# Output projections of a four-layer hybrid backbone: every lower half of the weight split made by VectorE instead of GpSimd

## The chip, the cores and the metric

The kernel runs on one core of one Trainium2 chip. The metric is the device time of the whole program in microseconds (us). One execution of each kernel is recorded by the hardware profiler; its rows are what the text quotes. Engines are named as in the profile: PE is TensorE (PEld its weight loads), DVE is VectorE, ACT is ScalarE, POOL is GpSimd, SP is the engine that issues the weight loads.

## What is computed

One inference step through four layers, on 128 context tokens and 256 latent tokens of width 2048. Layers 0 and 3 mix tokens by latent attention, layer 1 by a state-space scan with a gated linear unit, layer 2 by gated linear attention. The reference, cut to what matters here:

```python
for l in range(DEPTH):
    shift, scale, gate = split(silu(c) @ ada_w[l] + ada_b[l])      # for c_ctx and for c
    h = rms_norm(x, norm_pre[l]) * (1 + scale) + shift
    o = mixer(h)                       # attention, state space, or linear attention
    out = o @ w_out                    # the output projection: 384 x 2048 by 2048 x 2048
    x = x + gate * rms_norm(out, norm_post[l])
```

All inputs are float32. The kernel keeps that precision by splitting each operand of a large product into an upper half (rounded to the fast float32 format of PE) and a lower half (what is left), and adding three products: upper by upper, upper by lower, lower by upper.

## The kernel before

**Chunks.** Every weight matrix is streamed from memory in chunks of 128 x 2048 words (1 MB). An output projection `out0` to `out3` is 16 chunks: 4 groups of 512 output columns, each of 4 chunks along the 2048 inputs. Here the chunks of a projection are counted 0 to 15; chunk n is step n mod 4 of group n div 4. A chunk goes through four engines:

- SP loads it into one of four slots of `raw` (`load_chunk`, L327). The slot must have been released by what was loaded into it four loads earlier: for a weight chunk by its `lo_ready`, for a chunk of modulation weights by its sums (`ada_summed`).
- ACT copies it into `w_hi` (L588); it needs the chunk's landing and that PE has done with chunk n-2, since `w_hi` and `w_lo` have two slots.
- DVE (L604) or POOL (L596) makes the lower half `w_lo` = `raw` - `w_hi` and counts `lo_ready`. `by_pool(n)` says which of the two: POOL makes chunks 3 to 15 of `out0` and `out1` and 4 to 15 of `out2`; besides these, 7 chunks of `gate0` and 14 of `glu1`. DVE makes all of `out3`.
- PE multiplies (`tile_sums`, L373): three tiles of tokens, 12 matmuls each, 36 for a chunk, after waiting for `lo_ready`.

**What else DVE does there.** In the first three layers, an output projection carries the modulation of a later layer: four groups of `ada_w`, 64 steps (`dve_ada_step`), each of two SCALAR_TENSOR_TENSOR with an accumulator read (L500), in sets of four steps for each 1 MB of `raw`. Chunks 1 to 12 have five steps each, chunk 13 has four. Nothing on PE waits for these sums until the end of chunk 14 (L463). When a group of columns is complete, ACT squares its three tiles (L1204) and DVE multiplies them by the gate (L1420, three instructions); after group 2 two small ones follow (L1435, L1437).

**The order on DVE** is the program order of `stream`, which runs over the steps and in each makes chunk n+1 before the steps that belong to chunk n, with one step of the latter ahead of it where the set of four was begun earlier (`early`):

```python
for a, k in steps[:early]:
    dve_ada_step(a, k)
...
    if not (eng == "dve" and by_pool(chunk(name, g, s))):
        split_chunk(eng, name, g, s)
...
for a, k in steps[early:]:
    dve_ada_step(a, k)
```

**The order on POOL** is `fetch_x`: it broadcasts rows for the sums and the gates, and then alternates between `pool_splits` and the three DMAs that bring x back for the residual sum (L2081, placed behind chunks 7, 9 and 11), and ends with the rest of its splits in `pool_program`.

Of the kernel before, what the change touches and what calls it, by code (L numbers as in the profile page):

```python
# [42 lines left out]
X_BACK = (8, 10, 12)  # L43
# [137 lines left out]
def build(nc, ins, outs, consts, layers=range(DEPTH)):  # L181
    ctx = ExitStack()
    with ctx:
# [3 lines left out]
        def sem(name):  # L187
            return ctx.enter_context(nc.semaphore(name))
# [62 lines left out]
        lo_ready = sem("lo_ready")  # L251
# [34 lines left out]
        def chunk(name, g, s):  # L286

            return DENSE[name, g, s]
# [135 lines left out]
        def set_taken(f):  # L424

            return ADA_TENSOR + len(ADA_READ) + 2 * f + 1
# [89 lines left out]
        def pool_silu(pool, r):  # L516

            c0, c1, _, _ = SETS[[f for f in SILU_PLACED if SILU_PLACED[f] == r][0]][2]
            to = view(c0, 2, c1 - c0)[:, :, 0:GC]
            for q in range(4):  # L520
                nc.gpsimd.dma_start(to[32 * q:32 * q + 32, :, :],
                                    silu_dram[:, q * GC:(q + 1) * GC].unsqueeze(0).broadcast_to([32, 2, GC])).then_inc(silu_in, 16)
# [84 lines left out]
        def by_pool(n):  # L607

            name, g, s = dense[n] if n >= 0 else ("", 0, 0)
            first, end = {"gate0": (3, 10), "out0": (3, 16), "glu1": (2, 16), "out1": (3, 16), "out2": (4, 16)}.get(name, (99, 99))  # L610
            return first <= 4 * g + s < end

        def pool_splits(name, first, end):
            for n in range(first, end):
                split_chunk("pool", name, n // 4, n % 4)

        def split_next(eng, name, g):

            n = chunk(name, g, chunks_of(name) - 1) + 1 if name else 0
            if n < len(dense) and not (eng == "dve" and by_pool(n)):  # L620
                split_chunk(eng, *dense[n])
# [45 lines left out]
        def h_quarter(name, q):  # L667

            return 4 * H_SETS.index(name) + q + 1
# [1379 lines left out]
        def parked(l):  # L2049

            return sum(1 for m in layers if m <= l)

        def park_x(pool, l):

            if l != layers[0]:
                pool.wait_ge(x_added, NT * (parked(l) - 1))
                if l != 2:
                    pool_silu(pool, {1: 2, 3: 6}[l])
                nc.gpsimd.dma_start(x_dram.rearrange("t p d -> p t d"), x).then_inc(x_saved, 16)
                pool.wait_ge(x_saved, 16 * (parked(l) - 1))  # L2060

        def fetch_x(pool, l):

            pool.wait_ge(h_lo_ready, h_quarter(f"mix{l}", 3))
            if l != layers[-1]:
                pool_silu(pool, (1, 4, 5)[l])
            pool_gates(pool, l)
            if l == 1:
                pool.wait_ge(ada_turned, set_taken(3))
            for t, n in enumerate(X_BACK):  # L2070
                if l != layers[-1]:
                    pool_splits(f"out{l}", X_BACK[t - 1] if t else 3 + (l == 2), n)
                else:
                    pool.wait_ge(lo_ready, chunk(f"out{l}", n // 4, n % 4) + 1)
                if l == layers[0]:
                    src = x_sample[:, t - 1, :] if t else x_prompt
                else:
                    src = x_dram[t]
                if t:
                    pool.wait_ge(x_back, 16 * (NT * (parked(l) - 1) + t))  # L2080
                nc.gpsimd.dma_start(x[:, t, :], src).then_inc(x_back, 16)  # L2081

        def pool_gates(pool, l):

            pool.wait_ge(gates_ready, 2 * parked(l))
            nc.gpsimd.dma_start(gates_dram[l].rearrange("c (k p) -> (c k) p", p=P), gate_rows).then_inc(gates_moved, 16)
            pool.wait_ge(gates_moved, 16 * (2 * parked(l) - 1))
            nc.gpsimd.dma_start(gate_bc, gates_dram[l].unsqueeze(0).broadcast_to([P, 2, D])).then_inc(gates_moved, 16)
# [92 lines left out]
        def pool_s5_rows(pool):  # L2181
            nc.gpsimd.dma_start(a_re, w["s5_a_re"].rearrange("b d (g h) n -> (b d g) (h n)", h=2)).then_inc(poles_in, 16)
            nc.gpsimd.dma_start(a_im, w["s5_a_im"].rearrange("b d (g h) n -> (b d g) (h n)", h=2)).then_inc(poles_in, 16)
            nc.gpsimd.dma_start(dt2, w["s5_log_dt"].rearrange("b d (g h) -> (b d g) h", h=2)).then_inc(poles_in, 16)
            for r, name in enumerate(("s5_c_re", "s5_c_im")):
                for d in range(2):
                    nc.gpsimd.dma_start(rowc[:, r, d, :, :], w[name][0, d].rearrange("(t g) p n -> (g p) t n", g=8))\
                        .then_inc(c_rows_in, 16)
            for r, name in enumerate(("s5_b_re", "s5_b_im")):
                nc.gpsimd.dma_start(rowb[:, r, :], w[name].rearrange("b d (g h) n p -> (b d g) (h n p)", h=2)).then_inc(b_rows_in, 16)  # L2190
# [370 lines left out]
        def pool_s5_slices(pool):  # L2561
            for eng in ("act", "dve"):
                pool.wait_ge(fill_taken[eng], FILL_TAKER.count(eng))
            chunk_landed(pool, "ada", ADA_START - 1, 3)
            pool_store_slices(0)
            pool_store_slices(1)
            slices_stored(pool, 0)
            pool_load_slice(0)
            pool_store_slices(2)
            slices_stored(pool, 1)  # L2570
            pool_store_slices(3)
            pool_load_slice(1)
            slices_stored(pool, 2)
            slices_stored(pool, 3)
# [487 lines left out]
        def pool_program(pool):  # L3062
            nc.gpsimd.memset(rows_v, 0.0).then_inc(zeroed, 1)
            pool.wait_ge(zeroed, 1)
            for name, src in (("c_ctx", w["c_ctx"].rearrange("(k p) -> k p", p=P)),
                              ("c", w["c"].rearrange("b (k p) -> (b k) p", p=P)),
                              ("ident", None),
                              ("b_glu", w["s5_b_glu"].rearrange("b (k p) -> (b k) p", p=P)),
                              ("d", w["s5_d"].rearrange("b (k p) -> (b k) p", p=P)),
                              ("norm_pre", w["norm_pre"].rearrange("l (k p) -> (l k) p", p=P)),  # L3070
                              ("norm_post", w["norm_post"].rearrange("l (k p) -> (l k) p", p=P)),
                              ("gla_b_g", w["gla_b_g"].rearrange("b d (k p) -> (b d k) p", p=P))):
                if name == "ident":
                    nc.gpsimd.dma_start(ident[:, :], consts["ident"]).then_inc(conditions_in, 16)
                else:
                    tile_, col = VEC[name]
                    nc.gpsimd.dma_start(rows_v[col:col + src.shape[0], tile_, :], src)\
                        .then_inc(conditions_in if name[0] == "c" else inputs_in, 16)
            for l in range(DEPTH):
                nc.gpsimd.dma_start(rows_v[(l % 2) * 64:(l % 2) * 64 + 48, 2 + l // 2, :],  # L3080
                                    w["ada_b"][l].rearrange("(j p) -> j p", p=P)).then_inc(inputs_in, 16)
            pool_s5_rows(pool)
            nc.gpsimd.dma_start(x[:, 0, :], x_prompt).then_inc(x_in, 16)
            nc.gpsimd.dma_start(x[:, 1:3, :], x_sample).then_inc(x_in, 16)
            pool.wait_ge(silu_ready, 2)
            nc.gpsimd.dma_start(silu_dram.rearrange("c (k p) -> (c k) p", p=P), silu_rows[0:32, :]).then_inc(silu_in, 16)
            pool.wait_ge(silu_in, 16)
            pool_s5_slices(pool)
            for l in layers:
                park_x(pool, l)  # L3090
                if l == 0:
                    pool_s5_prepare(pool)
                if l % 3 == 1:
                    pool_s5(pool, l)
                if l % 3 == 0:
                    pool_mla(pool, l)
                if l % 3 == 2:
                    pool_gla(pool, l)
                fetch_x(pool, l)
                if l != layers[-1]:  # L3100
                    pool_splits(f"out{l}", X_BACK[-1], 16)


        def pool_mla(pool, l):
# [77 lines left out]
        block.scalar(act_program)  # L3182
        block.vector(dve_program)
        block.gpsimd(pool_program)
        block.sync(sp_program)

# [23 lines left out]
```

## Time and profile before

| what | us |
|---|---|
| median of 3 runs (lowest, highest) | 3020.0 (3011.46, 3020.93) |
| the profiled execution | 3019.38 |
| its span in the profile | 3017.6 |
| PE busy in the span | 2881.3 (95%) |
| DVE busy | 1950.7 (65%) |
| ACT busy | 1062.6 (35%) |
| POOL busy | 515.9 (17%) |

The span is what the trace covers, from the first instruction to the last; the execution's own time is 1.8 us longer. Matmuls overlap, so that the busy time of PE says only that it had work; a wait of PE shows as idle time in front of a matmul, in square brackets in the timeline, with what released it.

### The profile page before, as it was taken

To read this page: it belongs to the slowest core of one execution; us is meant where nothing else is said; L and a number is where in the kernel's file an instruction comes from. 1 tells how busy PE (TensorE), PEld (TensorE's weight loads), DVE (VectorE), ACT (ScalarE), POOL (GpSimd) and SP (SyncE) were. 2 spreads that over 40 slices of the span, in tenths; PEclk is the share of its full clock that TensorE was granted. 3 is DMA by queue.
4 is the path that set the end of the run, shared out by engine and by line. 5 is a ranking of instruction groups with operands and counts; after the bars stand their busy time and mean duration, and the time that the engine had idled before them with its cause. 6 is when DMAs were issued, how large, how long until landed. Compare 5 with 4: busy or idle time off the path is not lost.

```text
span 3017.6 us, 46347 instructions
## 1 busy us (share of the span) xinstructions
PE 2881.3 (95%) x18667; PEld 2536.6 (84%) x18667; DVE 1950.7 (65%) x4035; ACT 1062.6 (35%) x1500; POOL 515.9 (17%) x435
## 2 busy tenths in 40 slices
PE   5789999999999999889998999999999999999998
PEld 2578889987778999879987887988878999997877
DVE  4489896764586765658786684755487774245543
ACT  1444443233424223233424344234324223323332
POOL 2034432300152110004453000000053000000000
PEclk7899999999999999899999999999999999999999
DMA  9989996731286898696686443653386665431133
GB/s 375 348 298 363 352 352 218 260 117 57 73 325 229 229 255 292 243 345 221 250 329 229 152 154 113 220 198 112 122 328 217 227 207 176 130 98 56 53 131 139
DMA packets 244550, 648.13 MB, mean 215 GB/s; under 512 B 22768, under 2 KB 56272, under 8 KB 218864
## 3 DMA queue, kind: packets, MB, share of 16 engines
q1 hardware_dynamic: 215184, 524.58, 49.9%
q0 software_dynamic: 29152, 120.59, 11.1%
q8 instruction: 147, 2.41, 0.3%
q14 instruction: 67, 0.55, 0.1%
HBM read 573.07 MB, written 71.97 MB: 214 GB/s over the span
## 4 chain that ended last, share of the span: by engine, by line
PE 80%; DMA 8%; DVE 6%; ACT 2%; DVEq 1%; issue 1%; POOL 1%; ACTq 1%; SPq 0%; POOLq 0%
PE bank L369 39%; PE bank L373 21%; DMA raw<-in_ada_w 3%; PE bank L1061 3%; PE bank L1055 3%; PE bank L1076 2%; DMA raw<-in_mla_w_in 2%; PE bank L1102 1%; PE bank L1080 1%; DMA s_in_dram<-arena 1%; PE bank L1714 1%; PE bank L436 1%; DVE w_lo L604 1%; ACT hT_hi L677 1%; DMA s_slices_dram<-scratch 1%; PE bank L2818 1%
## 5 line engine op out<-in xcount | busy, mean ns | idle before, releaser
L588 ACT ACTIVATE w_hi<-raw 128x2048 fp32r<-128x2048 f32 (+2 forms) x349 | 519.7, 1507 | 1137.4 <-PE bank L369 590.4
L369 PE MATMUL bank<-hT_hi,w_hi 128*128 128x384 f32 x2592 | 878.2, 339 | 9.5 <-ACT scratch L1179 6.2
L369 PE MATMUL bank<-hT_lo,w_hi 128*128 128x384 f32 x2592 | 868.8, 335 | 0.0
L369 PE MATMUL bank<-hT_hi,w_lo 128*128 128x384 f32 x2592 | 868.7, 335 | 0.0
L604 DVE TENSOR_TENSOR w_lo<-raw,w_hi 128x2048 fp32r<-128x2048 f32 (+2 forms) x290 | 481.8, 1680 | 426.4 <-ACTq L589 422.9
L369 PEld LDWEIGHTS bank<-hT_hi,w_hi 128*128 128x128 f32 x2592 | 488.9, 189 | 23.5 <-issue 17.5
L369 PEld LDWEIGHTS bank<-hT_lo,w_hi 128*128 128x128 f32 x2592 | 488.6, 189 | 0.3
L369 PEld LDWEIGHTS bank<-hT_hi,w_lo 128*128 128x128 f32 x2592 | 488.4, 188 | 0.0
L373 PE MATMUL bank<-w_hi,hT_hi 128*128 128x512 f32 x1056 | 415.9, 394 | 13.2 <-DVEq L605 8.8
L373 PE MATMUL bank<-w_hi,hT_lo 128*128 128x512 f32 x1056 | 412.8, 391 | 0.0
L373 PE MATMUL bank<-w_lo,hT_hi 128*128 128x512 f32 x1056 | 412.7, 391 | 0.0
L500 DVE SCALAR_TENSOR_TENSOR arena<-raw,bank 128x512 f32<-128x512 f32 x512 | 350.0, 684 | 59.8 <-DMA raw<-in_ada_rows 44.5
L500 DVE SCALAR_TENSOR_TENSOR raw<-raw,bank 128x512 f32<-128x512 f32 x512 | 339.6, 682 | 5.9 <-issue 0.4
L596 POOL TENSOR_TENSOR w_lo<-raw,w_hi 128x2048 fp32r<-128x2048 f32 x59 | 272.4, 4618 | 252.5 <-ACTq L589 248.9
L684 ACT ACTIVATE arena<-bank 128x512 f32<-128x512 f32 (+5 forms) x298 | 152.1, 529 | 358.2 <-PE bank L436 63.8
L373 PEld LDWEIGHTS bank<-w_hi,hT_hi 128*128 128x128 f32 x1056 | 199.3, 189 | 58.2 <-DVEq L605 10.9
L373 PEld LDWEIGHTS bank<-w_hi,hT_lo 128*128 128x128 f32 x1056 | 199.1, 189 | 41.7
L373 PEld LDWEIGHTS bank<-w_lo,hT_hi 128*128 128x128 f32 x1056 | 199.4, 189 | 40.9
L2426 DVE TENSOR_TENSOR arena<-arena 128x896 f32<-128x896 f32 (+1 forms) x128 | 139.6, 1152 | 5.4 <-issue 4.0
L436 PE MATMUL bank<-raw,silu_pad 128*32 128x512 f32 x512 | 75.0, 665 | 31.9 <-DMA raw<-in_ada_w 31.2
L1061 PE MATMUL bank<-w_hi,hT_hi 128*128 128x256 f32 x512 | 99.3, 288 | 0.0
L2599 POOL DMA_DIRECT2D s_k_dram<-arena x128 | 76.5, 605 | 132.0 <-DVE arena L2471 124.0
(351 smaller groups left out, 2859.5 us busy)
## 6 DMA issues: line engine op xcount, KB each, us to landing
raw<-in_ada_rows SPq DMA_DIRECT2D x128, 1024.0 KB, 6.2
raw<-in_ada_w SPq DMA_DIRECT2D x64, 1024.0 KB, 9.1
raw<-in_mla_w_in SPq DMA_DIRECT2D x64, 768.0 KB, 7.6
raw<-in_gla_w_in SPq DMA_DIRECT2D x48, 1024.0 KB, 5.2
raw<-in_mla_w_in SPq DMA_DIRECT2D x40, 1024.0 KB, 5.3
raw<-in_mla_w_out SPq DMA_DIRECT2D x32, 1024.0 KB, 5.2
raw<-in_s_w_in SPq DMA_DIRECT2D x32, 1024.0 KB, 8.6
s_out_dram<-arena POOLq DMA_DIRECT2D x32, 512.0 KB, 6.2
```

Of the source, the lines that this page charges most:

```text
L369: mm = nc.tensor.matmul(banks[m][0:width, 0:TOK], wp[:, k, at:at + width], hp[:, kt, :], start=(first and n == 0), stop=(last and n == 2))
L373: mm = nc.tensor.matmul(banks[m][:, 0:cols], hp[:, kt, n_tile * P:(n_tile + 1) * P], wp[:, k, 0:cols], start=(first and n == 0), stop=(las ...
L436: mm = nc.tensor.matmul(banks[4][32 * k:32 * k + 32, :], silu_pad[:, at:at + 32], raw_of("ada", a, s)[:, k, :], start=(s == 0), stop=(s == ...
L500: nc.vector.scalar_tensor_tensor(out=got if c else products_of(f), in0=got, scalar=1.0, in1=banks[4 + c][:, :], op0=ALU.mult, op1=ALU.mult ...
L588: nc.scalar.activation(dst, src_, ACT.Copy)
L596: nc.gpsimd.tensor_tensor(dst, src_, pick(w_hi, *part)[0], ALU.subtract).then_inc(lo_ready, 1)
L604: nc.vector.tensor_tensor(dst, src_, pick(w_hi, *part)[0], ALU.subtract)
L684: return nc.scalar.activation(out, in_, ACT.Copy)
L1055: mm = nc.tensor.matmul(bank[:, 0:KEYS], wp[:, slot, kt, j * 256:j * 256 + P], cp[:, kt, :], start=(kt == 0 and m == 0), stop=(kt == 3 and ...
L1061: mm = nc.tensor.matmul(bank[:, (t % 2) * 256:(t % 2 + 1) * 256], cp[:, kt, t * P:(t + 1) * P], wp[:, slot, kt, :].rearrange("p (h x) -> p ...
L2426: nc.vector.tensor_tensor(to, powers, f, ALU.mult)
L2599: nc.gpsimd.dma_start(k_dram[hb, j].rearrange("q g n -> g q n"), kw[:, (7 - j) * SC:(7 - j) * SC + 128])\
```

## The change

`by_pool` no longer names the three output projections, and `fetch_x` and `pool_program` no longer make their chunks on POOL. Since `stream` asks `by_pool`, DVE now makes them at their place in its order. POOL waits for `lo_ready` of chunks 8, 10 and 12 ahead of the three DMAs of x, which is what it did in layer 3 already.

```diff
         def by_pool(n):
 
             name, g, s = dense[n] if n >= 0 else ("", 0, 0)
-            first, end = {"gate0": (3, 10), "out0": (3, 16), "glu1": (2, 16), "out1": (3, 16), "out2": (4, 16)}.get(name, (99, 99))
+            first, end = {"gate0": (3, 10), "glu1": (2, 16)}.get(name, (99, 99))
             return first <= 4 * g + s < end
...
             for t, n in enumerate(X_BACK):
-                if l != layers[-1]:
-                    pool_splits(f"out{l}", X_BACK[t - 1] if t else 3 + (l == 2), n)
-                else:
-                    pool.wait_ge(lo_ready, chunk(f"out{l}", n // 4, n % 4) + 1)
+                pool.wait_ge(lo_ready, chunk(f"out{l}", n // 4, n % 4) + 1)
...
                 fetch_x(pool, l)
-                if l != layers[-1]:
-                    pool_splits(f"out{l}", X_BACK[-1], 16)
```

DVE's order in `out1`, before: the steps of chunks 1 and 2 of the modulation sums (L500) in one run behind the two copies that open a set.

```order
L489 COPY bank<-arena 128x512
L491 COPY bank<-arena 128x512
L500 SCALAR_TENSOR_TENSOR arena<-raw,bank 128x512 x2
L500 SCALAR_TENSOR_TENSOR raw,arena<-raw,bank 128x512
L500 SCALAR_TENSOR_TENSOR arena<-raw,bank 128x512
L500 SCALAR_TENSOR_TENSOR raw,arena<-raw,bank 128x512
L500 SCALAR_TENSOR_TENSOR arena<-raw,bank 128x512
L500 SCALAR_TENSOR_TENSOR raw,arena<-raw,bank 128x512 x2
L500 SCALAR_TENSOR_TENSOR arena<-raw,bank 128x512 x2
L500 SCALAR_TENSOR_TENSOR raw,arena<-raw,bank 128x512
```

The same place now: behind the twelfth SCALAR_TENSOR_TENSOR (six steps) comes the lower half of chunk 3.

```order
L500 SCALAR_TENSOR_TENSOR raw,arena<-raw,bank 128x512 x2
L500 SCALAR_TENSOR_TENSOR arena<-raw,bank 128x512 x2
L500 SCALAR_TENSOR_TENSOR raw,arena<-raw,bank 128x512
L500 SCALAR_TENSOR_TENSOR arena<-raw,bank 128x512
L604 TENSOR_TENSOR w_lo<-raw,w_hi 128x2048
L500 SCALAR_TENSOR_TENSOR raw,arena<-raw,bank 128x512
L500 SCALAR_TENSOR_TENSOR arena<-raw,bank 128x512
L500 SCALAR_TENSOR_TENSOR raw,arena<-raw,bank 128x512 x2
```

So it goes on: a lower half behind every four or five steps, 13 more instructions of L604 in each of `out0` and `out1` and 12 in `out2`. On POOL in `out1`, before (`x_saved_dram` holds x, `gates_dram` the gates):

```order
L2088 DMA arena<-gates_dram 128x4096
L596 TENSOR_TENSOR w_lo<-raw,w_hi 128x2048 x5
L2081 DMA arena<-x_saved_dram 128x2048
L596 TENSOR_TENSOR w_lo<-raw,w_hi 128x2048 x2
L2081 DMA arena<-x_saved_dram 128x2048
L596 TENSOR_TENSOR w_lo<-raw,w_hi 128x2048 x2
L2081 DMA arena<-x_saved_dram 128x2048
L596 TENSOR_TENSOR w_lo<-raw,w_hi 128x2048 x4
L2059 DMA x_saved_dram<-arena 128x3x2048
```

and now (the line numbers are those of the changed kernel, three lower):

```order
L521 DMA arena<-silu_dram 32x2x512 x4
L2083 DMA gates_dram<-arena 32x128
L2085 DMA arena<-gates_dram 128x4096
L2078 DMA arena<-x_saved_dram 128x2048 x3
L2059 DMA x_saved_dram<-arena 128x3x2048
```

Nothing but DMAs is left there on POOL.

## Rows read from the trace of the kernel before

**Rows 1.** The page, busy time of the engines
```profile
PE 2881.3 (95%) x18667; PEld 2536.6 (84%) x18667; DVE 1950.7 (65%) x4035; ACT 1062.6 (35%) x1500; POOL 515.9 (17%) x435
```

**Rows 2.** Stretches: length; busy PE, PEld, DVE, ACT, POOL; clock, DMA share, GB/s
```profile
1508.00:1623.00 115.00, 114.70 (x512) 94.62 (x512) 90.38 (x273) 32.22 (x33) 62.71 (x18) 1.00 0.86 316
845.00:937.00 92.00, 91.60 (x400) 75.40 (x400) 68.13 (x211) 24.71 (x23) 52.62 (x15) 0.98 0.85 315
2192.00:2293.00 101.00, 101.00 (x441) 82.94 (x442) 78.20 (x243) 29.35 (x31) 57.00 (x15) 0.97 0.83 309
2889.00:3004.00 115.00, 113.75 (x502) 93.88 (x501) 40.83 (x28) 34.44 (x35) 2.68 (x5) 1.00 0.39 138
```

**Rows 3.** Chain of waits in out0 (start us, us, what)
```profile
832.07 6.71 DMA raw<-in_mla_w_out
...
840.82 4.54 POOL w_lo L596
...
845.40 91.66 PE bank L373 x396
```

**Rows 4.** Chain of waits in out1
```profile
1508.30 114.58 PE bank L373 x504
```

**Rows 5.** Chain of waits in out2
```profile
2191.79 100.97 PE bank L373 x432
```

**Rows 6.** Timeline of PE: restarts (idle before, releaser in brackets)
```profile
824.41 0.50 PE L373 MATMUL bank<-w_hi,hT_hi 128*128 128x512 f32 x1 [1.25 <-DVEq L605]
...
845.40 0.50 PE L373 MATMUL bank<-w_hi,hT_hi 128*128 128x512 f32 x1 [4.38 <-POOL w_lo L596]
...
2191.79 0.79 PE L373 MATMUL bank<-w_hi,hT_hi 128*128 128x512 f32 x1 [4.29 <-DVEq L605]
```

**Rows 7.** The instructions that write w_lo (ns min/median/max)
```profile
L604 DVE TENSOR_TENSOR w_lo<-raw,w_hi x290: 680/2285/2295, 124.3 to 2995.2; 128x2048 fp32r<-128x2048 f32 x79, 128x1024 fp32r<-128x1024 f32 x66
L596 POOL TENSOR_TENSOR w_lo<-raw,w_hi x59: 4528/4618/4657, 507.8 to 2286.7; 128x2048 fp32r<-128x2048 f32 x59
```

**Rows 8.** Timeline of DVE: the split of chunk 3 in out2
```profile
2189.42 2.29 DVE L604 TENSOR_TENSOR w_lo<-raw,w_hi 128x2048 fp32r<-128x2048 f32 x1
2191.82 0.69 DVE L500 SCALAR_TENSOR_TENSOR raw<-raw,bank 128x512 f32<-128x512 f32 x1
```

**Rows 9.** Timeline of DVE in out0: first step, groups 0 and 2 written
```profile
826.97 0.69 DVE L500 SCALAR_TENSOR_TENSOR arena<-raw,bank 128x512 f32<-128x512 f32 x1
...
845.71 1.88 DVE L1420 TENSOR_TENSOR arena<-bank,arena 128x512 f32<-128x512 f32 x3
847.51 0.67 DVE L500 SCALAR_TENSOR_TENSOR raw<-raw,bank 128x512 f32<-128x512 f32 x1
...
913.96 0.15 DVE L1435 TENSOR_REDUCE small<-small 128x3 f32<-128x9 f32 x1
...
914.27 0.68 DVE L500 SCALAR_TENSOR_TENSOR raw<-raw,bank 128x512 f32<-128x512 f32 x1
```

**Rows 10.** Timeline of DVE in out1: first step
```profile
1513.02 0.69 DVE L500 SCALAR_TENSOR_TENSOR arena<-raw,bank 128x512 f32<-128x512 f32 x1
```

**Rows 11.** Chain of waits in out2: first step
```profile
2181.87 0.71 DVE arena L500 x2
```

**Rows 12.** Waits of DVE in out0, out1, out2 (us, times, longest)
```profile
DVE arena L500 <- DMA raw<-in_ada_rows: 6.6, 5, 3.0
...
DVE arena L500 <- DMA raw<-in_ada_rows: 6.9, 6, 2.7
...
DVE arena L500 <- DMA raw<-in_ada_rows: 7.9, 4, 3.0
```

**Rows 13.** DMA issues (KB each, median us to landing)
```profile
raw<-in_ada_rows SPq DMA_DIRECT2D x128, 1024.0 KB, 6.2
...
arena<-x_saved_dram POOLq DMA_DIRECT2D x9, 1024.0 KB, 7.1
```

**Rows 14.** Timeline of ACT in out1: upper half of chunk 3
```profile
1516.86 1.92 ACT L588 ACTIVATE w_hi<-raw 128x2048 fp32r<-128x2048 f32 x1 [7.78 <-PE bank L373]
```

## Prediction, on record before the changed kernel was run

> **What bounds the kernel now.** Begin with the page: PE has work for 95% of the span, DVE for 65% and POOL for 17% [rows 1]. That average suggests that DVE has room for POOL's share. Whether it has must be read from the stages that the change touches, so the second view is the busy time by stretch [rows 2]. In `out1` DVE is busy for 90.4 of 115 us and POOL for 62.7; in `out3`, which carries no modulation sums, DVE for 40.8. The reader should see that the three stages are the ones where DVE is already three quarters full.
>
> The third view is the chain of waits. In `out1` it is one run of 504 matmuls, 14 chunks, in 114.58 us: 8.18 us a chunk without a wait [rows 4]. In `out2` the run is 432 matmuls, 12 chunks, in 100.97 us [rows 5], and in `out0` 396, 11 chunks, in 91.66 us [rows 3]; at 8.18 each these would be 98.2 and 90.0, so 2.8 and 1.6 us went to a lower granted clock (0.97 and 0.98, [rows 2]). PE sets the end in all three. POOL stands in the chain once: in `out0` chunk 4 waits for its load, for ACT and for POOL's 4.54 us [rows 3], a wait of PE of 4.38 us [rows 6].
>
> **The change, term by term.** Removed: 38 splits on POOL at 4.618 us [rows 7], 175 us that no one waits for but once. Added: 38 on DVE at 2.285 us [rows 7]. What one costs DVE is read from a split that stands between two steps, from its start to that of the next instruction: 2191.82 - 2189.42 = 2.40 us [rows 8].
>
> Now add up DVE's work between the first step and chunk 13, the last chunk ahead of which it is loaded fully. A modulation step: 15 steps stand between 826.97 and 845.71, so 18.74 / 15 = 1.25 us [rows 9]. Writing a group: 847.51 - 845.71 = 1.8 us [rows 9]. Five steps and a split are 6.25 + 2.40 = 8.65 us for a chunk, against 8.18 us of PE. DVE becomes the bound by 0.47 us a chunk, and by 1.8 us more at each group's end. Up to the end of the split of chunk 13 it has
>
> - 56 steps (five for each of chunks 1 to 11, and the one ahead of the split): 70.0 us,
> - 11 splits (chunks 3 to 13): 26.4 us,
> - three groups to write, 5.4 us, and the two small instructions behind group 2, 914.27 - 913.96 = 0.3 us [rows 9]: 5.7 us,
>
> together 102.1 us. Then PE runs chunks 13 and 14, 16.4 us; DVE has only four steps and a split (7.4 us) left for each, less than 8.18, so it no longer delays it. So chunk 14 should end 118.5 us after the first step:
>
> - `out0`: 826.97 + 118.5 = 945.5, before 845.40 + 91.66 = 937.1 [rows 3, 9]: +8.4
> - `out1`: 1513.02 + 118.5 = 1631.5, before 1508.30 + 114.58 = 1622.9 [rows 4, 10]: +8.6
> - `out2`: 2181.87 + 118.5 = 2300.4, before 2191.79 + 100.97 = 2292.8 [rows 5, 11]: +7.6. Its split of chunk 3 was already DVE's, and is among the 11.
>
> Sum +24.6 us. What follows chunk 14 (the sums taken, the last group written, the norm) has the same order as before and shifts with it.
>
> **What could add to it or hide it.** POOL's removed path: in `out0` the 4.38 us wait ahead of chunk 4 [rows 6] goes no earlier than DVE's order lets it. DVE now reaches chunk 3 after six steps, at 826.97 + 7.5 = 834.5, makes it by 836.9, and PE, done with chunk 2 at 824.41 + 8.18 = 832.6 [rows 6], waits some 4.2 us there instead; chunk 4 is ready after 11 steps and 2 splits, at 845.5, as before. Nothing won; both are inside the sum.
>
> Upper halves: ACT starts chunk n+2 when PE has done with chunk n and takes 1.92 us [rows 14]; DVE asks for it 6.25 us after it has made chunk n+1, by which time the upper half has been there for some 4 us, since PE began chunk n two DVE periods earlier. Loads: each 1 MB of modulation weights waits for a slot that DVE itself releases. In the order of loads and steps the shortest distance from such a release to the step that needs the load is four steps and a split, 5.0 + 2.4 = 7.4 us, against 6.2 us to land [rows 13]. So I take 0 for waits of DVE on loads; the bound above is that the waits seen before, 6.6 + 6.9 + 7.9 = 21.4 us [rows 12], all remain. They arose because DVE ran ahead of the loads, which it no longer does. The three DMAs of x now follow chunks 8, 10 and 12; they land 7.1 us later [rows 13], and from the split of chunk 12 to the end of chunk 15 it is over three chunks, 24 us: 0. If that cover were gone, the residual sum would be late by what is missing of the 7.1 us.
>
> The clock: PE now waits 0.4 to 2.6 us ahead of most chunks. The trace of before has no such pattern. Its nearest rows are the waits of 4.38 and 4.29 us [rows 6], each followed by a stretch below full clock that cost 1.6 and 2.8 us [rows 3, 5]. While DVE is the bound, PE makes up for such a stretch from its waits; only one over chunks 13 to 15 costs. Bounds: 0, and 3 x 2.8 = 8.4 us. I take one such stretch in the three stages, at 1.6 us, since most waits are shorter than those two. The chance of a lower price for the split: by its duration alone, 2.29 instead of 2.40, 33 x 0.11 = 3.6 us less.
>
> Sum: 24.6 + 1.6 = 26.2 us. The profiled execution took 3019.38 us, 0.6 below the median of 3020.0, so the working gives 3045.6 against that execution and **3046** against the median.
>
> **Rivals.**
>
> *The split is cheaper, so it pays (faster).* On DVE a lower half takes 2.29 instead of 4.62 us, and the only place where this conversion is in the chain, chunk 4 of `out0`, gets 2.3 us shorter, with the 1.6 us of low clock behind it: 3020 - 3.9 = 3016. Beside it, the Trainium skill (GPSIMD Engine Reference, Engine selection) advises VectorE for elementwise work because GpSimd needs about twice the time on two-input operations; by that rule, the change should gain, and the trace agrees with the ratio, 4618 to 2285 ns [rows 7]. It decides where DVE's steps and split fit into 8.18 us, that is, where five steps cost under 5.78 instead of 6.25 us. The rows speak against: busy 90.4 us and 13 splits of 2.40 make 121.6 in a window of 115 [rows 2]. Chance 0.07, the cases within 0.3% of no change included (a part hidden that I do not see).
>
> *DVE starves (slower still).* Late steps release slots late, loads land late, and DVE waits for them as before: 24.6 + 21.4 gives 3066. For it: DMA is at 0.83 to 0.86 of its share in these stages [rows 2], and the margin of 7.4 over 6.2 us is thin. Against: DVE is slower, so the same bytes have more time. Chance 0.07.
>
> *The clock falls again and again.* Where a wait ahead of each chunk brings one stretch at 1.6 us a chunk, PE takes 9.8 us a chunk and is the bound again: 12 chunks from chunk 3 are 117.6 us, from 836.9, 1524.7 and 2191.8 on. That is +17, +19 and +17 us: 3073. The Trainium skill (TensorE: Matmul & The Clock Gate, HAM oscillation) describes such a fall at every tile of a kernel that waits ahead of each; no run here shows it yet. Against: those two stretches followed waits of over 4 us. Chance 0.04.
>
> That the change does not do what it says is excluded by DVE's order, which has 38 more instructions of L604.
>
> **How the numbers follow.** A difference of 0.3%, 9 us, is about what a measurement of this kernel tells from none. The forecast has 0.82; its own range is 3036 (the cheaper split, no low clock, and a few us of spread between runs) to 3056 (all of the clock's bound). The range given is 3036 to 3064: it adds the cases in which part of the waits on loads remains, and leaves out the clock's rival and the faster one. Slower by over 0.3%: 0.82 + 0.07 + 0.04, less 0.01 for a forecast that comes out under 9 us, 0.92. Within 0.3%: 0.06, faster: 0.02.
>
> **What the changed profile would show.** In the three stages POOL has only DMAs; DVE is busy for over 95% from the first step to the split of chunk 13, with no wait on the modulation loads; its steps and splits stand 8.65 us apart. PE shows waits released by DVE at L605, about 15 us in each stage: about 4 us ahead of chunk 3 in `out0` and `out2`, 2.4 us ahead of chunks 5, 9 and 13 (the ones behind a written group), and 0.4 us ahead of most others. The chain of waits runs there over DVE instead of PE. `gate0`, `glu1` and `out3` keep their lengths. The prediction is wrong if PE has no waits there, if DVE waits for loads by more than 5 us in a stage, or if the time is outside 3036 to 3064.

## The result, and the profile after

The changed kernel takes **3056.65 us** (median; 3054.22 to 3058.63), the kernel before 3016.91 on the same occasions (3011.46 to 3020.93). The ratio is 1.0133, with a 95% interval of 1.0120 to 1.0147: slower by 39.7 us. The forecast was 3046 us, 26 us slower, with a range of 3036 to 3064. The direction and the range hold; a third of the loss was not in the sum.

The page of the changed kernel, beside [rows 1]:

```profile
PE 2892.0 (95%) x18667; PEld 2539.6 (83%) x18667; DVE 2030.4 (67%) x4073; ACT 1062.0 (35%) x1500; POOL 342.4 (11%) x397
...
PE 71%; DVE 15%; DMA 8%; ACT 2%; DVEq 2%; issue 1%; POOL 1%; ACTq 0%; SPq 0%; POOLq 0%
...
L373 PE MATMUL bank<-w_hi,hT_hi 128*128 128x512 f32 x1056 | 421.9, 400 | 37.8 <-DVEq L605 22.8
```

The last line in the page of the kernel before:

```profile
L373 PE MATMUL bank<-w_hi,hT_hi 128*128 128x512 f32 x1056 | 415.9, 394 | 13.2 <-DVEq L605 8.8
```

The 38 lower halves have moved: POOL is 174 us less busy, DVE 80 us more. DVE now holds 15% of the chain of waits instead of 6%, and PE is idle for 37.8 instead of 13.2 us ahead of the matmuls of L373. The page names L605, the splits, for only 22.8 of these.

The stages again by stretch, from the first modulation step to the point where DVE takes the sums (L557), which follows the end of chunk 14. Columns as in [rows 2]; first the kernel before, then the changed one:

```profile
1513.02:1623.15 110.13, 110.13 (x494) 90.85 (x493) 86.11 (x267) 31.29 (x32) 62.19 (x17) 1.00 0.86 318
826.97:937.31 110.34, 105.96 (x467) 86.95 (x467) 86.03 (x267) 29.37 (x31) 60.99 (x16) 0.98 0.86 321
2181.87:2293.03 111.16, 106.86 (x466) 87.50 (x465) 88.14 (x269) 29.38 (x31) 57.57 (x16) 0.97 0.83 308
```

```profile
1520.38:1644.50 124.12, 114.82 (x494) 92.93 (x493) 114.83 (x280) 31.28 (x32) 2.19 (x4) 0.96 0.78 289
827.53:949.22 121.69, 111.26 (x467) 89.47 (x466) 114.82 (x280) 29.36 (x31) 1.61 (x3) 0.94 0.80 298
2203.53:2327.63 124.10, 110.61 (x465) 88.88 (x464) 114.81 (x280) 29.36 (x31) 2.18 (x4) 0.94 0.76 282
```

The stages grew by 11.35 (`out0`), 13.99 (`out1`) and 12.94 us (`out2`), 38.3 together. In `out1` PE was busy for 110.13 of 110.13 us; now it is busy for 114.82 of 124.12. From the first step to the end of the split of chunk 13 (1520.38 to 1622.58) DVE is busy for 100.2 of 102.2 us. Between the stages nothing was changed, and the stretches there differ by a few us from execution to execution: the one from `out0` to `out1` took 575.7 us before, 571.2 in the changed kernel and 570.4 in another (`last_three` below). So the two profiled executions differ by 34.8 us (3054.22 against 3019.38), which is the 38.3 of the stages less those 4.5, and about 1 us elsewhere; the medians differ by 39.7.

Why it is 14 us and not 8.6 in `out1`, the chain of waits shows. From the first step to 1617 us it is made almost wholly of DVE's pieces; the last of the longer ones are

```profile
1609.65 2.20 DVE w_lo L604
1611.98 0.76 DVE raw L500 x3
1613.92 0.69 DVE arena L500 x2
1617.80 26.43 PE bank L373 x108
1644.43 2.96 PE bank L373 x12
```

and PE and DVE around 1617.80 in the timeline (the second fence is DVE's):

```profile
1611.84 0.39 PE L373 MATMUL bank<-w_hi,hT_lo 128*128 128x512 f32 x1
1617.80 0.77 PE L373 MATMUL bank<-w_hi,hT_hi 128*128 128x512 f32 x1 [5.57 <-DVE arena L1420]
1618.37 0.63 PE L373 MATMUL bank<-w_lo,hT_hi 128*128 128x512 f32 x1
```

```profile
1609.57 2.28 DVE L604 TENSOR_TENSOR w_lo<-raw,w_hi 128x2048 fp32r<-128x2048 f32 x1
1611.98 0.69 DVE L500 SCALAR_TENSOR_TENSOR raw<-raw,bank 128x512 f32<-128x512 f32 x1
...
1616.97 1.28 DVE L1420 TENSOR_TENSOR arena<-bank,arena 128x512 f32<-128x512 f32 x2
...
1620.29 2.29 DVE L604 TENSOR_TENSOR w_lo<-raw,w_hi 128x2048 fp32r<-128x2048 f32 x1
```

The reader is to see that chunk 12 was ready: its lower half (1609.57) ended at 1611.85. PE does not start it before 1617.80, since group 3 of an output projection sums into the banks of group 2, and those are free only when DVE has written group 2 (L1420). That write stands behind four modulation steps, 1611.98 to 1616.97. The same wait is 5.92 us in `out2` and 3.35 us in `out0`, where only the second and third tiles of chunk 12 need such a bank. The forecast does not have it.

And behind it the clock. PE's stretch of 3.4 us from that start, then the next, then the same length behind waits of 1.96 and 0.88 us earlier in that stage:

```profile
1617.80:1621.20 3.40, 3.40 (x8) 2.72 (x9) 3.32 (x9) 0.00 (x0) 0.00 (x0) 0.50 0.99 398
1621.20:1624.60 3.40, 3.40 (x16) 2.74 (x16) 3.18 (x6) 0.00 (x0) 0.00 (x0) 0.97 1.02 374
...
1585.84:1589.24 3.40, 3.40 (x11) 2.75 (x12) 3.26 (x11) 1.91 (x1) 0.00 (x0) 0.71 0.97 352
...
1566.80:1570.20 3.40, 3.38 (x15) 2.82 (x16) 3.31 (x11) 2.25 (x2) 0.00 (x0) 1.00 0.00 0
```

A granted clock of 0.50 is the lower of the two levels (1.2 GHz): 8 matmuls instead of 16. This time nothing makes up for it, because from here on PE is the bound: chunks 12 to 14 take 26.43 us instead of 3 x 8.18 = 24.55.

### The profile page after: what moved, and what is told of

Read it like the earlier page. It is cut to its first block, busy times and chain, and to the rows that moved or that the text cites. A ratio compares the mean times of both kernels' runs of the same rounds, so it can differ in the third digit from the quotient of the medians.

```text
span 3052.4 us, 46351 instructions
## 1 busy us (share of the span) xinstructions
PE 2892.0 (95%) x18667; PEld 2539.6 (83%) x18667; DVE 2030.4 (67%) x4073; ACT 1062.0 (35%) x1500; POOL 342.4 (11%) x397
## 4 chain that ended last, share of the span: by engine, by line
PE 71%; DVE 15%; DMA 8%; ACT 2%; DVEq 2%; issue 1%; POOL 1%; ACTq 0%; SPq 0%; POOLq 0%
PE bank L369 38%; PE bank L373 13%; DVE arena L500 4%; DMA raw<-in_ada_w 3%; DVE w_lo L604 3%; PE bank L1061 3%; DVE raw L500 3%; PE bank L1055 3%; PE bank L1076 2%; DMA raw<-in_mla_w_in 2%; DMA s_in_dram<-arena 1%; PE bank L1102 1%; PE bank L1080 1%; PE bank L1714 1%; DVE arena L2423 1%
## 5 line engine op out<-in xcount | busy, mean ns | idle before, releaser
L604 DVE TENSOR_TENSOR w_lo<-raw,w_hi 128x2048 fp32r<-128x2048 f32 (+1 forms) x328 | 568.7, 1750 | 427.4 <-ACTq L589 424.3
L373 PE MATMUL bank<-w_hi,hT_hi 128*128 128x512 f32 x1056 | 421.9, 400 | 37.8 <-DVEq L605 22.8
L373 PE MATMUL bank<-w_lo,hT_hi 128*128 128x512 f32 x1056 | 416.8, 395 | 0.0
L373 PE MATMUL bank<-w_hi,hT_lo 128*128 128x512 f32 x1056 | 416.4, 394 | 0.0
L500 DVE SCALAR_TENSOR_TENSOR arena<-raw,bank 128x512 f32<-128x512 f32 x512 | 350.0, 684 | 44.5 <-DMA raw<-in_ada_rows 26.7
L500 DVE SCALAR_TENSOR_TENSOR raw<-raw,bank 128x512 f32<-128x512 f32 x512 | 339.7, 682 | 9.7 <-issue 2.8
L373 PEld LDWEIGHTS bank<-w_hi,hT_hi 128*128 128x128 f32 x1056 | 201.8, 191 | 88.9 <-DVEq L605 30.1
L373 PEld LDWEIGHTS bank<-w_hi,hT_lo 128*128 128x128 f32 x1056 | 201.7, 191 | 43.0
L373 PEld LDWEIGHTS bank<-w_lo,hT_hi 128*128 128x128 f32 x1056 | 202.0, 191 | 41.3
L596 POOL TENSOR_TENSOR w_lo<-raw,w_hi 128x2048 fp32r<-128x2048 f32 x21 | 98.4, 4685 | 106.9 <-ACTq L589 106.9
L1484 DVE TENSOR_REDUCE small<-bank 128x1 f32<-128x384 f32 (+1 forms) x96 | 39.0, 461 | 91.4 <-PE bank L1080 89.5
```

What stands on the lines that cost most here:

```text
L373: mm = nc.tensor.matmul(banks[m][:, 0:cols], hp[:, kt, n_tile * P:(n_tile + 1) * P], wp[:, k, 0:cols], start=(first and n == 0), stop=(las ...
L500: nc.vector.scalar_tensor_tensor(out=got if c else products_of(f), in0=got, scalar=1.0, in1=banks[4 + c][:, :], op0=ALU.mult, op1=ALU.mult ...
L596: nc.gpsimd.tensor_tensor(dst, src_, pick(w_hi, *part)[0], ALU.subtract).then_inc(lo_ready, 1)
L604: nc.vector.tensor_tensor(dst, src_, pick(w_hi, *part)[0], ALU.subtract)
```

## Experiments

**Theory A:** DVE works its queue in order and is full; the loss is its own work up to the write of group 2, three chunks of PE behind that, and a stretch of low clock. **Rivals:** the lower half is slow or disturbing on DVE by itself; each handoff from ACT to DVE to PE costs; the loads suffer. In the table, each kernel stands against the one before on the same chip; the stages are those of one execution each. "Stages" are lengths from the first step to the taking of the sums, in `out0`, `out1`, `out2`.

| kernel | us | difference | ratio (95%) | stages |
|---|---|---|---|---|
| before | 3016.91 | | | 110.34, 110.13, 111.16 |
| the change | 3056.65 | +39.7 | 1.0133 (1.0120 to 1.0147) | 121.69, 124.12, 124.10 |
| only_out1 | 3030.59 | +15.3 | 1.0060 (1.0032 to 1.0089) | 109.01, 124.41, 110.78 |
| write_first | 3046.97 | +31.7 | 1.0106 (1.0083 to 1.0130) | 123.02, 120.27, 120.70 |
| dve_load | 3053.77 | +37.4 | 1.0127 (1.0101 to 1.0153) | 120.50, 124.72, 123.59 |
| dve_load_wf | 3045.07 | +29.6 | 1.0095 (1.0078 to 1.0113) | 119.09, 121.39, 121.05 |
| narrow_before | 3005.01 | -11.4 | 0.9966 (0.9951 to 0.9981) | 109.46, 110.21, 111.44 |
| narrow_after | 2998.83 | -16.4 | 0.9947 (0.9927 to 0.9967) | 105.32, 110.40, 108.20 |
| alternate | 3022.73 | +7.5 | 1.0030 (1.0014 to 1.0045) | 109.94, 112.54, 114.74 |
| last_four | 3024.82 | +9.4 | 1.0036 (1.0019 to 1.0052) | 112.00, 114.16, 113.56 |
| last_three | 3015.31 | +0.5 | 1.0005 (0.9988 to 1.0021) | 111.87, 110.31, 110.55 |
| pool3_out2 | 3015.22 | -1.1 | 1.0003 (0.9986 to 1.0019) | 110.11, 110.13, 112.24 |
| both | 3011.95 | -4.4 | 0.9994 (0.9975 to 1.0012) | 108.30, 111.22, 109.83 |

### Is the loss local and does it add up? (only_out1)

The change made in `out1` alone, in the kernel before.

```diff
-            first, end = {..., "out0": (3, 16), "glu1": (2, 16), "out1": (3, 16), "out2": (4, 16)}.get(name, (99, 99))
+            first, end = {..., "out0": (3, 16), "glu1": (2, 16), "out2": (4, 16)}.get(name, (99, 99))
...
-                if l != layers[-1]:
+                if l in (0, 2):
                     pool_splits(f"out{l}", X_BACK[t - 1] if t else 3 + (l == 2), n)
...
```

> The kernel before with the change made in out1 alone (13 lower halves moved). Theory A: the losses are local to each stage and add up; +14 us here (stage of out1 124 us from the first step to the end of chunk 14, against 110), out0 and out2 as before. Rival: the stages are coupled (loads and the clock carry over), then this is clearly less or more than 14, and out2 changes too.

`out1` took 124.41 us, within 0.3 us of the whole change; `out0` and `out2` kept their lengths within 1.3 us. The whole time, +15.3 us with an interval of about 10 to 27, agrees with the 14 expected but doesn't narrow it. Its wait for the bank is there too:

```profile
1615.10 0.77 PE L373 MATMUL bank<-w_hi,hT_hi 128*128 128x512 f32 x1 [6.00 <-DVE arena L1420]
```

The loss is made inside each stage and adds up over the three.

### Is the wait for the bank worth what it looks like? (write_first)

In the changed kernel, a complete group is written ahead of the modulation steps instead of behind them.

```diff
+                    first = write and eng == "dve" and name[:3] == "out" and s == chunks_of(name)
+                    if first:
+                        write(g)
                     for a, k in steps[early:]:
                         dve_ada_step(a, k)
...
-                if write:
+                if write and not first:
```

> The changed kernel, with VectorE writing a finished group of columns ahead of the modulation steps of the group's last chunk instead of behind them. Theory A (VectorE's in-order queue is the bound, and on top of it the first tiles of chunk 12 wait for PSUM banks that VectorE frees only behind those steps): the wait of TensorE released by the gate multiplication (5.6 and 5.9 us in out1 and out2, 3.4 in out0) disappears, chunk 12 starts with its lower half, and the three stages shrink from 121.7, 124.1 and 124.1 us to about 118 to 120 each: total about 26 us over the kernel before instead of 40. Theory B (the extra over the forecast is low clock that follows the many small waits, the bank wait being a symptom): the bank wait goes, but the end of chunk 14 hardly moves, total still 35 to 40 us over.

+31.7 instead of +39.7, between the 26 of theory A and the 35 to 40 of theory B; the two ratios' intervals, 1.0083 to 1.0130 and 1.0120 to 1.0147, touch, so the stages must decide. Waits of PE in `out1`:

```profile
PE bank L373 <- DVEq L605: 8.2, 7, 1.9
PE bank L373 <- DVE arena L1423: 1.0, 1, 1.0
```

The wait for the bank fell from 5.57 to 1.0 us (5.92 to 1.37 in `out2`, 3.35 to none in `out0`), and `out1` and `out2` became 3.9 and 3.4 us shorter. `out0` didn't gain (123.02 against 121.69): there the bank had cost little, DVE, asked to write earlier, now waits 2.0 us for ACT's squares, and PE's last wait, 2.25 us, is followed by a stretch at a granted clock of 0.53. PE's last wait is now the one ahead of chunk 13 in all three stages, and ends 104.5, 103.4 and 103.8 us behind the first step: with the bank out of the way, the path is the one of the forecast (102.1 us of DVE, then two chunks). So what is left in `out1`, 10.1 us over before, is mostly the queue's own length. Some 6 us in the stages, 8 in the medians, of the whole loss are the order's doing and not the work's.

### Is it the lower half, or only DVE's time? (dve_load, dve_load_wf)

The kernel before, lower halves left on POOL, and at each of the 38 places on DVE a sum over 128 x 2048 words that nothing reads.

```diff
+        def dve_extra():
+            nc.vector.reduce_sum(small[:, 56:57], ident[:, :].unsqueeze(1).broadcast_to([P, 16, P]), AX.XY)
+            nc.vector.drain()
...
+                        elif name[:3] == "out":
+                            dve_extra()
...
+                        if eng == "dve" and name[:3] == "out" and g < groups - 1 and by_pool(chunk(name, g + 1, 0)):
+                            dve_extra()
```

> The kernel before, in which GpSimd goes on making the lower halves, but VectorE gets, at each of the 38 places where the changed kernel has one, a sum over 128x2048 words of a constant that nobody uses (about 2.3 us with its drain). TensorE never waits for this work itself. Theory A (VectorE's queue is over-full, and what TensorE gets from it, the freed PSUM banks of chunk 12 and the slots of raw that the modulation steps release, comes late whoever makes the lower halves): three stages of 122 to 125 us, a bank wait of 5 to 6 us ahead of chunk 12, total 30 to 40 us over the kernel before. Theory C (the loss comes from TensorE waiting directly for the moved lower halves): stages stay near 110 to 114 us, total at most 10 us over.

```profile
L628 DVE TENSOR_REDUCE small<-ident x38: 2273/2280/2287, 830.9 to 2314.3; 128x1 f32<-128x2048 f32 x38
```

+37.4 us, with stages within 1.2 us of the change's, although POOL still makes the lower halves. PE's waits in `out1` name POOL, and the bank wait is there too, 4.4 us against the 5 to 6 expected (4.18 in `out2`, 1.22 in `out0`):

```profile
PE bank L373 <- POOL w_lo L596: 4.7, 3, 2.3
PE bank L373 <- DVE arena L1428: 4.4, 1, 4.4
```

POOL is late because its chunks are. What ACT waits for ahead of the upper halves in `out1`, in the kernel before and then here:

```profile
ACT w_hi L588 <- PE bank L373: 48.0, 8, 7.8
ACT arena L1204 <- PE bank L373: 14.3, 9, 2.0
ACT w_hi L588 <- DMA raw<-in_s_w_out: 13.8, 2, 7.4
```

```profile
ACT w_hi L588 <- DMA raw<-in_s_w_out: 49.1, 9, 10.4
ACT w_hi L588 <- PE bank L373: 28.3, 4, 12.9
```

Nine chunks instead of two are waited for from memory: a slot of `raw` that held modulation weights is released by DVE's steps, and the chunk loaded into it comes later by what DVE is behind. The loads show it: from 1510 us to the end of the stage, SP waited 97.8 us for DVE's products ahead of them, against 34.6 in the kernel before. So DVE's delay reaches PE here by another way, over the slot, ACT and POOL, and is as long: who makes the lower half hardly matters; 2.3 us more on DVE per chunk does. This decides against the rival that the instruction or its handoff costs by itself.

The same load with the write ahead of the steps:

```diff
+                    first = write and eng == "dve" and name[:3] == "out" and s == chunks_of(name)
+                    if first:
+                        write(g)
...
-                if write:
+                if write and not first:
```

> The kernel before with the sum of 2.28 us on VectorE at each of the 38 places (the lower halves stay on GpSimd), and with a complete group of columns written ahead of the modulation steps that stood ahead of that write. Theory A (the loss is VectorE's queue in order: its own work plus the bank of group 3 that waits behind the steps of chunk 11): the wait for the bank (4.43 us in out1, 4.18 in out2, 1.22 in out0 with the sum alone) falls under 1.5 us in each stage and the kernel takes 5 to 10 us less than with the sum alone: +25 to +33 us against before. Rival (released slots of raw and late lower halves are all that costs; the bank only shows what would be waited for anyway): the bank wait is replaced by another wait of the same length and the time stays at +36 to +40.

+29.6: inside theory A's +25 to +33. The bank wait is gone from all three stages. The waits on POOL rise from 4.7 to 7.8 us, so that a part of the rival is true: some of what the bank held back would have waited for something else. What is won, 7.3 us over the three stages and 7.8 in the medians, is as much as in write_first.

```profile
PE bank L373 <- POOL w_lo L596: 7.8, 6, 3.6
```

### With room on DVE (narrow_after, narrow_before)

The modulation products run over 256 of their 512 columns, in the changed kernel and, as a control, in the kernel before. Half of each product is left out of the modulation sums.

```diff
-                nc.vector.scalar_tensor_tensor(out=got if c else products_of(f), in0=got, scalar=1.0, in1=banks[4 + c][:, :], ...
+                nc.vector.scalar_tensor_tensor(out=(got if c else products_of(f))[:, 0:256], in0=got[:, 0:256], scalar=1.0, in1=banks[4 + c][:, 0:256], ...
```

> The changed kernel with every modulation product on 256 instead of 512 columns (the other half of each product is left out, in all stages), so that a step costs VectorE about 0.7 instead of 1.25 us and a chunk about 5.9 instead of 8.65. Theory A: the loss is gone, the time is at or a few us under that of the kernel before (3005 to 3020), and lower halves are ready ahead of TensorE. Rival (the loss lies in the hand-off of the lower half itself, its drain and its place in the queue): most of the 40 us stays, 3040 or more.

> The kernel before with every modulation product on 256 instead of 512 columns (half of each product left out): the control for the changed kernel with the same cut, which took 2998.8 us. Theory A: with room on VectorE the move costs nothing and pays by the shorter conversion where loads are the bound, so this control lies 0 to 6 us above 2998.8. Rival (the move has a cost of its own beside VectorE's load): this control is 5 us or more below.

```profile
L500 DVE SCALAR_TENSOR_TENSOR arena<-raw,bank x512: 415/418/424, 492.3 to 2494.3; 128x256 f32<-128x256 f32 x171
```

A product takes 418 instead of 684 ns, a chunk on DVE drops below PE's 8.18 us, and the loss is gone: -16.4 us with the lower halves on DVE, -11.4 with them on POOL. The control lies 6.2 us above, at the edge of the 0 to 6 expected. The intervals overlap, so that a gain from the move isn't settled; a loss like that of the real change is excluded. `out0` shows where one would come from: 105.32 against 109.46 us, with the wait ahead of chunk 4 ([rows 6]; 3.17 us in the control) gone: a single wait of 0.77 us is left in that stage. The rival "the split is cheaper, so it pays" describes this kernel, not the real one.

### A share of the chunks (alternate, last_four, last_three)

The kernel before with only the even chunks of the three projections on DVE (18 of them).

```diff
-            return first <= 4 * g + s < end
+            return first <= 4 * g + s < end and not (name[:3] == "out" and s % 2 == 0)
...
-                split_chunk("pool", name, n // 4, n % 4)
+                if by_pool(chunk(name, n // 4, n % 4)):
+                    split_chunk("pool", name, n // 4, n % 4)
```

> The kernel before with only every second lower half of the three projections moved to VectorE (those of even chunks; 18 instead of 38). Two chunks then cost VectorE 12.5 + 2.4 = 14.9 us against 16.4 of TensorE. Theory A (VectorE's load per chunk decides): no loss, 0 to 3 us either way. Rival (each lower half that stands in VectorE's queue behind a run of steps costs a wait of its own): about half of the 40 us, so +15 to +20.

+7.5 us, more than the 0 to 3 expected, though DVE, with six lower halves in a stage instead of thirteen, now has time over. Something besides the sum of the work costs. The next kernel puts only the last four chunks on DVE, where few steps are left (in this and the next one `pool_splits` asks `by_pool` as above):

```diff
-            return first <= 4 * g + s < end
+            return first <= 4 * g + s < end and not (name[:3] == "out" and 4 * g + s >= 12)
...
```

> The kernel before with only chunks 12 to 15 of out0, out1 and out2 made by VectorE (12 of the 38 lower halves), behind the write of group 2 and with 9 modulation steps left. VectorE's work from the first step to the end of the split of chunk 13 is then 70.0 + 2 x 2.4 + 5.7 = 80.5 us, under PE's. Theory A: no loss, -2 to +3 us against before, and the wait for the bank of group 3 stays under 1.5 us. Rival (each lower half on VectorE costs about the same, 39.7 / 38 = 1.05 us each, wherever it stands): +12 us or so.

+9.4 us: theory A, as it stood, missed, and the rival's 12 was nearer. PE waits 2.12 us for the bank in `out1` and 2.15 in `out2`, over the 1.5 expected, and not at all in `out0`. The chain of waits in `out1` shows what it lacked:

```profile
1519.91 77.76 PE bank L373 x343
...
1597.75 1.92 ACT w_hi L588
...
1599.72 2.29 DVE w_lo L604
...
1607.21 0.61 DVE arena L1421
...
1607.96 26.38 PE bank L373 x108
```

The lower half of chunk 12 stands ahead of chunk 11's steps and of the write of group 2. Its upper half can't be made before PE has done with chunk 10 (1597.7), so DVE, which has time now and is early, stands still for 2.7 us in front of it; four steps and the write follow, the bank comes 2.1 us late, and a stretch of low clock follows: 26.38 us for three chunks again. Together 3.9 us, and the stage grew by 4.0. In `out2` the same wait had no such stretch behind it, and the stage grew by 2.4. POOL had taken this wait for the upper half where nothing was queued behind it. If that is the cause, giving chunk 12 alone back to POOL must remove nearly all of the loss:

```diff
-            return first <= 4 * g + s < end
+            return first <= 4 * g + s < end and not (name[:3] == "out" and 4 * g + s >= 13)
...
```

> The kernel before with only chunks 13 to 15 of out0, out1 and out2 made by VectorE (9 of the 38 lower halves); chunk 12, whose lower half stood ahead of the write of group 2 and waited for its upper half, is GpSimd's again. Theory (what the last four cost was that write: a lower half made ahead of its upper half's time holds VectorE back, and the bank of group 3 is late): no wait of TensorE for that bank over 0.5 us, the stages grow by under 1.5 us each, -3 to +3 us against before. Rival (VectorE's waits for upper halves cost by themselves, or each lower half on VectorE costs 9.4 / 12 = 0.8 us): +7 us or more.

+0.5 us, no difference that can be measured, and the chain of `out1` is PE's alone as in [rows 4]:

```profile
1503.77 110.16 PE bank L373 x485
```

No stage has a wait for the bank. (`out0` is 1.5 us longer there; its wait ahead of chunk 4 was 5.30 instead of 4.38 us.) Nine lower halves on DVE cost nothing that can be measured; one more in each stage, ahead of the write, costs 9 us in the medians, and 3.9 and 3.0 us of it are seen in `out1` and `out2` (0.1 in `out0`). The same price for each lower half, 7 us or more for nine, is excluded by last_three. The 7.5 us of alternate are explained only in part. In `out1`, where DVE waited 4.8 us for upper halves, PE waited 1.65 us for the bank, and the stage grew by 2.4. In `out2`, which grew by 3.6, no wait for the bank is seen: there PE waited 5.33 us instead of 4.29 ahead of chunk 3 and 1.90 for POOL ahead of chunk 11. What made these longer is open.

### Is there a better mix? (pool3_out2, both)

Chunk 3 of `out2` to POOL as in the other two (pool3_out2), and with it chunk 4 of `out0` to DVE (both), the two places with a wait in the kernel before. The diff is that of both, without its edits of POOL's list.

```diff
-            first, end = {..., "out2": (4, 16)}.get(name, (99, 99))
-            return first <= 4 * g + s < end
+            first, end = {..., "out2": (3, 16)}.get(name, (99, 99))
+            return first <= 4 * g + s < end and not ((name, g, s) == ("out0", 1, 0))
...
```

> The kernel before with one more lower half on GpSimd, chunk 3 of out2, which VectorE makes behind six modulation steps while TensorE waits 4.29 us. GpSimd is free at 2184.1, so it is ready at 2188.8 instead of 2191.7: 2.9 us earlier, with part of the 2.8 us of low clock behind that wait: 3 to 5 us faster than the kernel before by theory A; no gain if the wait is set by the load or the upper half.

> The kernel before with chunk 3 of out2 moved to GpSimd and chunk 4 of out0, the one lower half of GpSimd that TensorE waits for, moved to VectorE. By theory A a move pays where the conversion is what TensorE waits for and VectorE has room: 2.2 us for the second, 2.9 for the first, and up to 4 of low clock: 4 to 9 us faster than the kernel before.

Neither can be told from the kernel before; the gains of 3 to 5 and 4 to 9 us that were expected did not come. In pool3_out2 PE's wait ahead of chunk 3 of `out2` fell as expected, by 2.9 us, from 4.29 to 1.40. But a wait of 4.44 us for POOL then stands ahead of chunk 4, which is late because its load is (the chain of waits holds 7.39 us of the load, 1.92 of ACT and 4.55 of POOL there), and the 11 chunks behind it take 92.85 us instead of 90.0. In both, these two waits are 1.96 and 3.90 us. The removed part of the wait had hidden the next one. In `out0` of both, PE's wait ahead of chunk 4 is 2.29 us and the stage 108.30; in the kernels that make chunk 4 as before, the wait is between 3.06 and 5.30 us and the stage between 109.0 and 112.0, so that this may be a gain. Over the whole program the interval of the ratio, 0.9975 to 1.0012, takes in 1. Of the kernels that compute the whole result, none is shown to beat the one before.

## Why the prediction was right, and where it fell short

- **DVE becomes the bound: right.** Steps and splits stand packed. In `out1` the splits of chunks 3 and 13 start 92.37 us apart; ten periods of 8.65 and 5.7 for three writes and the two small instructions would be 92.2. Only as a mean is 8.65 right: single distances are 7.47 to 10.72 us, by whether four, five or six steps, or five and a write, stand between. The split of chunk 13 ended at 1620.29 + 2.29 - 1520.38 = 102.2 us behind the first step; the working said 102.1. dve_load shows that it is this time on DVE that counts.
- **"Then PE runs chunks 13 and 14, 16.4 us": the step that failed.** By the time DVE had made chunk 13, PE was not ready for it. The last thing DVE owed PE was the first tile of group 2's write, 97.4 us behind the first step, and behind it PE has three chunks: 97.42 + 24.55 = 122.0, against 118.5. The forecast counted the three writes (L1420) as DVE's work and never asked who waits for them, though its own terms would have given this: 102.1, less the split (2.40), a step (1.25) and the write with its two small instructions (2.1), plus its first tile (0.6), is 96.95. In sum over the stages 1.3 + 3.5 + 3.8 = 8.6 us.
- **The clock: mechanism right, size too small.** One stretch at 1.6 us was assumed in the three stages. There was one in each, right behind the wait for the bank, at 1.7, 1.9 and 1.6 us: 5.2, inside the bound of 8.4. So 24.6 + 8.6 + 5.2 = 38.4 against 38.3 measured in the stages; as the last two terms are read from the same trace, this says where the time went and is no test of the account. The test is write_first. In the forecast the term had 1.6.
- **No waits of DVE on modulation loads: right.** They fell from 6.6, 6.9 and 7.9 us [rows 12] to none; in `out1` it waits 2.7 us for ACT's upper halves, behind the split of chunk 13, where PE is the bound again, and 1.1 us for nothing shown. The rival "DVE starves" is out. The three DMAs of x cost nothing visible: the stretch behind `out0` is no longer than before, the one behind `out1` by 0.3 us (559.03 against 558.72).
- **Waits ahead of chunks: half right.** Those of about 4 us ahead of chunk 3 are there (4.14 us in `out0`, 4.61 in `out2`), and of those behind written groups the one ahead of chunk 9 (1.93 to 1.96 in each stage; forecast 2.4). Ahead of chunk 5 only `out1` has one, 0.73 us, and ahead of chunk 13 there is none, since PE is held at chunk 12 by the bank. Ahead of the others PE shows 0.16 to 0.88 us at one or two chunks only. The sum in `out1`, 3.7 us on L605 and 5.6 on L1420, is less than the 15 us forecast: there, PE's slow stretches take part of the time (114.82 us busy instead of 110.13).
- **The rival of the clock falling at each chunk: wrong.** Behind the wait of 0.88 us the granted clock stayed at 1.00 (above); behind those of 1.93 to 1.96 us it was 0.64 to 0.71 in the next 3.4 us, behind 5.57 us 0.50. The Trainium skill (TensorE: Matmul & The Clock Gate, HAM oscillation) describes a fall at each tile of a kernel that waits ahead of each; here that happened only at the longer waits.
- **The faster rival: wrong.** The ratio of 4618 to 2285 ns held. By the Trainium skill (GPSIMD Engine Reference, Engine selection) elementwise work belongs on VectorE because GpSimd needs about twice the time; the trace agrees on the time (4618 to 2285 ns), and the runs disagree on the choice, by 39.7 us, since POOL's 4.6 us stood beside PE's 8.18 and DVE's 2.4 did not fit in.

## What to carry to other kernels

Add up an in-order engine's queue not only to its last product but to each thing it releases (a buffer, a bank, a slot), and count what the waiting engine still has to do behind that; the latest of these sums sets the stage. An engine that is slow but idle is the cheaper place for work that has to wait for someone, because nothing is queued behind its wait. Before moving work to a busy engine, place a dummy of the same length there: it gives the loss without the rest of the change.

## What was unexpected in the hardware

A wait of PE can cost more than its length when PE is the bound behind it. Waits of 5.57 us (the change) and 2.12 us (last_four) for the same bank in `out1` were both followed by three chunks in 26.4 instead of 24.55 us, 1.8 us more; so the shorter wait cost nearly double. In the kernel before, the waits of 4.38 and 4.29 us [rows 6] had 1.6 and 2.8 us of this behind them.

The length of the wait alone does not tell whether the clock falls. Here are the stretches behind the two waits for the bank in last_four, 2.12 us in `out1` and 2.15 in `out2`:

```profile
1607.96:1611.40 3.44, 3.44 (x11) 2.80 (x12) 3.36 (x9) 0.67 (x1) 0.00 (x0) 0.72 0.73 280
2279.60:2283.00 3.40, 3.40 (x15) 2.81 (x16) 3.32 (x9) 0.65 (x1) 0.00 (x0) 1.00 0.70 270
```

After the same wait the granted clock is 0.72 in one stage and 1.00 in the other. Elsewhere it fell behind waits of 1.90 us (0.54, `out2` of alternate) and of 2.25 us (0.53, `out0` of write_first), and stayed at 1.00 behind one of 1.65 us (`out1` of alternate). Each of these is a single execution; what decides between the two cases is open. For a forecast, the low clock behind a wait of about 2 us is a chance and not a fixed price.
